# Three more groups of modulation columns summed on VectorE in a two-layer encoder kernel

## The diff under test

Groups 4, 9 and 13 join the groups that are summed on VectorE, which makes thirteen of sixteen. The first three FFNs now have four summed groups each. In the up steps VectorE still takes one unit. In down steps it takes two, until the 32 units are done in step 27. The fourth group has its accumulator over `h` in the first FFN of a layer, and over the position tables in the second, so the tables are loaded again for layer 1. Its partition sum lies in the last down step and its `select` behind it. In layer 1 the scale group of the first FFN now comes before its shift group. The three pair lists of the moved groups leave the up steps.

```diff
-ADA_GROUPS = [(0, 1), (0, 0)] + [(0, k) for k in range(2, 9)] + [(1, k) for k in range(9)]
+ADA_GROUPS = [(0, 1), (0, 0)] + [(0, k) for k in range(2, 9)] + [(1, 1), (1, 0)] + [(1, k) for k in range(2, 9)]
...
-SUMMED = {(0, 0): (3, 5, 6), (0, 1): (8, 10, 11), (1, 0): (12, 14, 15), (1, 1): (17,)}
-PAIR_STEPS = {2: (3, 6), 4: (12, 14), 9: (12, 15), 13: (12, 15)}
-FIRST_SUM, SUM_EVERY = 1, 8
-SUM_STEPS = (10, 18, 26)
+SUMMED = {(0, 0): (3, 4, 5, 6), (0, 1): (8, 9, 10, 11), (1, 0): (12, 13, 14, 15), (1, 1): (17,)}
+PAIR_STEPS = {2: (3, 6)}
+FIRST_SUM = 1
+SUM_STEPS = (10, 18, 25, 29)
...
-def sum_part(l, f, i):
-
-    part, k = divmod(i - FIRST_SUM, SUM_EVERY)
-    return (part, k) if i >= FIRST_SUM and part < len(SUMMED[l, f]) else None
+def sums_at(l, f, i):
+
+    if i < FIRST_SUM:
+        return []
+    units = [i - FIRST_SUM] if i < UP else [UP - FIRST_SUM + 2 * (i - UP) + j for j in range(2)]
+    return [divmod(u, 8) for u in units if u < 8 * len(SUMMED[l, f])]
...
 def loads_at(l, f, i):
 
-    out = []
-    now = sum_part(l, f, i - AHEAD)
-    if now:
-        out.append(8 * SUMMED[l, f][now[0]] + now[1])
+    out = [8 * SUMMED[l, f][part] + k for part, k in sums_at(l, f, i - AHEAD)]
     if i < UP + DOWN:
         pairs = pairs_at(l, f, i)
         late = pairs_at(l, f, UP + DOWN)
-        if late and i >= UP + DOWN - 3:
-            pairs = pairs + [late[i - UP - DOWN + 3]]
+        if i == UP + DOWN - 1:
+            pairs = pairs + late[:2]
     else:
-        pairs = pairs_at(l, f, i)[3:]
+        pairs = pairs_at(l, f, i)[2:]
...
+        acc_h = nc.alloc_sbuf_tensor_at("acc_h", [P, 2, 1024], F32, offset=h_at)
...
-        def acc_of(part, g):
-
+        def acc_of(f, part, g):
+
+            if part == 3:
+                return acc_h[:, g:g + 1, :] if f == 0 else tab[:, T_DC + 1024 * g:T_DC + 1024 * g + 1024].unsqueeze(1)
             if part == 2:
                 return acc_end[:, g:g + 1, :]
...
-                if l < 1:
-                    sp.dma_start(tab[:, T_DC:], tables[:, T_DC:]).then_inc(tab_landed, 16)
+                sp.dma_start(tab[:, T_DC:], tables[:, T_DC:]).then_inc(tab_landed, 16)
...
@@ tensor, first_up_step
                     if k == KB - 1 and sq0:
                         sum_squares(sq0, 0)
+                        if n == 3:
+                            select(SUMMED[0, 1][3])
...
@@ tensor, ffn
                 if f == 0:
+                    select(SUMMED[l, f][3])
                     late = pairs_at(l, f, UP + DOWN)
...
-                    wait_apart(pe, mod_taken, FFN_GROUPS[l, f][-1] + 1)
+                    wait_apart(pe, mod_taken, SUMMED[l, f][:3][-1] + 1)
...
@@ scalar, ffn
-                    for group in done_at(l, f, UP + m):
-                        copy_rows(group)
+                    if m < DOWN - 2:
+                        for group in done_at(l, f, UP + m):
+                            copy_rows(group)
                     if m < DOWN - 1:
                         tail_blocks(l, f, m)
+                    if m == DOWN - 2:
+                        for group in done_at(l, f, UP + m) + done_at(l, f, UP + m + 1):
+                            copy_rows(group)
...
@@ vector, ffn
-                    sum_unit(l, f, i, 0)
+                    for part, k in sums_at(l, f, i):
+                        sum_unit(l, f, part, k, 0)
...
-                if scales:
-                    shift_columns(l * 3 + 3)
...
-                    for g in range(2):
-                        sum_unit(l, f, UP + m, g)
+                    for part, k in sums_at(l, f, UP + m):
+                        for g in range(2):
+                            sum_unit(l, f, part, k, g)
+                        dve.drain()
                     for group in selects_at(l, f, UP + m):
                         take(group)
+                        if scales and group == SUMMED[l, f][2]:
+                            shift_columns(l * 3 + 3)
...
+                if f == 0:
+                    take(SUMMED[l, f][3])
...
                 else:
+                    take(SUMMED[0, 1][3])
                     rstd_of(l * 3)
```

More of the change, by code:

```diff
@@ L690, in ada_sums @@
                 for g in range(2):
-                    acc = acc_of(part, g)
+                    acc = acc_of(f, part, g)
                     cols = acc.shape[2]
@@ L1468, in split, with sum_unit @@
                         .then_inc(lo_ready, 1)
[L1470 to L1474, removed]
+            def sum_unit(l, f, part, k, g):
                 n = 8 * SUMMED[l, f][part] + k
@@ L1477, in sum_unit @@
                     dve.wait_ge(*ada_land(n))
-                acc, c = acc_of(part, g), silu_c[:, g * KB + k:g * KB + k + 1]
+                acc, c = acc_of(f, part, g), silu_c[:, g * KB + k:g * KB + k + 1]
                 unit = ada_slot(n)[:].rearrange("p (a b) -> p a b", b=acc.shape[2])
@@ L1600, in ffn @@
                     gate_scaled(l, s0 + i, 0, f, i)
-                    sum_unit(l, f, i, 0)
+                    for part, k in sums_at(l, f, i):
+                        sum_unit(l, f, part, k, 0)
                     gate_product(l, s0 + i, 0, f, i)
                     split(l, s0 + i + 2)
-                    sum_unit(l, f, i, 1)
+                    for part, k in sums_at(l, f, i):
+                        sum_unit(l, f, part, k, 1)
                     g_tail(l, f, i)
@@ L1625, in ffn @@
                         lam_last(l)
+                if f == 0:
+                    take(SUMMED[l, f][3])
             def params(l, i):
                 if i == 3:
-                    dve.wait_ge(tab_landed, 16)
+                    dve.wait_ge(tab_landed, 16 * l + 16)
                     dve.wait_ge(param_landed, 64 * l + 64)
```

## What the kernel has to compute

```python
def _layer(x, c, pos, l, w_ada, b_ada, g_norm, w_ff_up, w_ff_down, ...):
    mod = (jax.nn.silu(c) @ w_ada[l] + b_ada[l]).reshape(B, N_SUB, 3, D_MODEL)[:, :, :, None, :]

    def pre(t, i):
        return _rms_norm(t, g_norm[l, i]) * (1.0 + mod[:, i, 1]) + mod[:, i, 0]

    x = x + 0.5 * mod[:, 0, 2] * _swiglu(pre(x, 0), w_ff_up[l, 0], w_ff_down[l, 0])
    mix, k_new, v_new, s_new = _token_mix(pre(x, 1), ...)
    x = x + mod[:, 1, 2] * mix
    x = x + 0.5 * mod[:, 2, 2] * _swiglu(pre(x, 2), w_ff_up[l, 1], w_ff_down[l, 1])
    return x, k_new, v_new, s_new
```

## The kernel as it stood

| what | value |
|---|---|
| median of 3 runs | 1343.86 us (1342.54 to 1344.3) |
| the profiled execution: its own time | 1342.07 us |
| the profiled execution: its span | 1340.0 us |
| PE busy | 1318.1 us (98%) |
| DVE busy | 964.8 us (72%) |
| ACT busy | 571.5 us (43%) |
| share of PE in the chain that ended last | 94% |
| share of DVE in that chain | 2% |
| L679 (`ada_pair`) in that chain | 1.6% |
| L695 (`ada_sums`) in that chain | 0.7% |
| granted TensorE clock | 1.00 of full speed in all slices |

### Its profile

How to read it: one execution, slowest core, us unless ns; L and a number is a source line. 1 busy time by engine, 2 the same in 40 slices (tenths; PEclk the granted TensorE clock), 3 DMA queues, 4 the chain that set the end, 5 groups by cost and what they waited for, 6 DMA issues and landing times.

```text
span 1340.0 us, 22787 instructions
## 1 busy us (share of the span) xinstructions
PE 1318.1 (98%) x9175; PEld 1212.9 (91%) x9175; DVE 964.8 (72%) x1622; ACT 571.5 (43%) x976; POOL 101.3 (8%) x85
## 2 busy tenths in 40 slices
PE   6999999999999999999999999999999999999998
PEld 3999999977678999999999999999677799999998
DVE  3599888457676998888659988853777689956532
ACT  5334334334545543344334444523454554434431
POOL 1000000102102200000110000011030130000000
PEclk9999999999999999999999999999999999999999
DMA  9989878726323678868546797883452247645661
GB/s 337 300 264 285 253 217 238 237 79 209 134 95 103 191 232 266 277 201 245 146 133 210 246 300 220 236 238 114 166 186 95 96 134 235 204 135 149 185 162 40
DMA packets 323176, 261.05 MB, mean 195 GB/s; under 512 B 8305, under 2 KB 288449, under 8 KB 322945
## 3 DMA queue, kind: packets, MB, share of 16 engines
q1 hardware_dynamic: 321984, 256.47, 62.8%
q0 software_dynamic: 1088, 3.15, 0.6%
HBM read 255.12 MB, written 4.46 MB: 194 GB/s over the span
## 4 chain that ended last, share of the span: by engine, by line
PE 94%; DVE 2%; SPq 1%; DMA 1%; POOL 1%; DVEq 0%; issue 0%; ACT 0%; ACTq 0%
PE ps L657 24%; PE ps L659 24%; PE ps L658 24%; PE ps L889 4%; PE ps L852 3%; PE ps L894 3%; PE ps L890 3%; PE ps L679 2%; PE ps L819 1%; PE ps L915 1%; PE ps L695 1%; PE ps L772 1%; PE ps L771 1%; PE ps L776 1%; DMA first_raw<-in_w_ada 1%; SPq L545 1%
## 5 line engine op out<-in xcount | busy, mean ns | idle before, releaser
L1467 DVE TENSOR_TENSOR w_lo<-raw,w_hi 128x1024 fp32r<-128x1024 f32 (+1 forms) x304 | 386.9, 1313 | 50.4 <-ACT w_hi L1164 49.3
L657 PE MATMUL ps<-h_hi,w_hi 128*128 128x322 f32 x1344 | 419.4, 312 | 0.0
L659 PE MATMUL ps<-h_hi,w_lo 128*128 128x322 f32 x1344 | 417.2, 310 | 0.0
L658 PE MATMUL ps<-h_lo,w_hi 128*128 128x322 f32 x1344 | 416.4, 310 | 0.0
L1164 ACT ACTIVATE w_hi<-raw 128x1024 fp32r<-128x1024 f32 (+1 forms) x304 | 324.5, 1115 | 199.9 <-PE ps L659 183.3
L657 PEld LDWEIGHTS ps<-h_hi,w_hi 128*128 128x128 f32 x1344 | 253.4, 189 | 6.5 <-issue 4.4
L658 PEld LDWEIGHTS ps<-h_lo,w_hi 128*128 128x128 f32 x1344 | 254.3, 189 | 0.0
L659 PEld LDWEIGHTS ps<-h_hi,w_lo 128*128 128x128 f32 x1344 | 252.5, 188 | 0.0
L1228 ACT ACTIVATE t_buf<-t_buf,shift_w 128x256 f32<-128x256 f32 (+1 forms) x176 | 65.9, 422 | 370.1 <-DVE t_buf L1561 370.1
L657 PE MATMUL ps<-g_hi,w_hi 128*128 128x320 f32 x704 | 217.8, 309 | 0.0
L658 PE MATMUL ps<-g_lo,w_hi 128*128 128x320 f32 x704 | 217.2, 309 | 0.0
(11 more groups left out here) (198 smaller groups left out, 1476.2 us busy)
## 6 DMA issues: line engine op xcount, KB each, us to landing
raw<-in_w_ff_up SPq DMA_DIRECT2D x176, 512.0 KB, 5.3
ada_raw<-in_w_ada SPq DMA_DIRECT2D x134, 512.0 KB, 7.0
raw<-in_w_ff_down SPq DMA_DIRECT2D x64, 704.0 KB, 6.5
raw<-in_w_in SPq DMA_DIRECT2D x48, 512.0 KB, 4.2
raw<-in_w_out SPq DMA_DIRECT2D x16, 512.0 KB, 4.3
first_raw<-in_w_ada SPq DMA_DIRECT2D x10, 512.0 KB, 9.7
arena<-in_cache_k SPq DMA_DIRECT2D x2, 1024.0 KB, 6.7
cache_val<-in_cache_v SPq DMA_DIRECT2D x8, 256.0 KB, 5.6
```

Source lines behind the costliest of these rows:

```text
L657: pe.matmul(out, hi, mhi, start=start, stop=False)
L658: pe.matmul(out, hi, mlo, start=False, stop=False)
L659: return pe.matmul(out, lo, mhi, start=False, stop=stop)
L1467: dve.tensor_tensor(w_lo[s % 2][:, cols], raw[s % 2][:, cols], w_hi[s % 2][:, cols], ALU.subtract)\
```

## Forecast, written ahead of the run

The prediction took TensorE to bound the kernel in the FFNs, so every stop counts in full: three moved groups at 2 x 1.94 - 1.07 = 2.8 us save 8.4 us, 1343.9 - 8.4 = 1335.5 us, range 1333.5 to 1340.0 us.

## Timing with the edit

The kernel now needs 0.71% less time.

The kernel after takes 1333.7 us (median of 4 runs, 1332.99 to 1334.17), the kernel before 1343.8 us in the same comparison. The ratio is 0.9929, with a 95% interval of 0.9918 to 0.9941, which is 10.1 us less (7.9 to 11.0 us). The predicted time was 1335.5 us, a gain of 8.4 us. The two profiled executions differ by 8.4 us in their span, 1340.0 against 1331.6 us.

A forecast was written before the change was run, and what follows sets the result against it.

The forecast's parts named there:

- Both terms of the sum: In the FFNs, per moved group: two TensorE stops of 1.94 us saved, one partition sum of 1.07 us paid.
- VectorE's price: Down steps: a second unit needs 2.5 to 3.1 us more, so VectorE falls behind about 1 us a step.
- 5 us of slack: First FFN's down steps: VectorE's split ends at 231.0 us, TensorE wants it at about 236.1 us.
- The way it could have gone wrong: Doubled down steps of 11.5 us: VectorE 9 us behind, TensorE waits 4 us per FFN, 1347.5 us; slower: chance 0.04.

## Afterwards

### Why the prediction was right

**The main cause.** The time fell because TensorE, which has no gap in the FFNs, lost stops, that is, matmuls of the modulation product between the two halves of a step. A group of modulation columns that TensorE multiplies itself stops it twice for 1.84 us, and a group that VectorE sums stops it once for 0.97 us. With the six stops of the three moved groups put back alone, on data already on the chip, and everything else left as changed, the kernel took 1345.9 us instead of 1333.7 us: all of the gain was gone, plus the price of the three added sums. With these three sums left out it took 1330.5 us. Both terms of the sum are thus measured by themselves: 12.2 us saved, 3.2 us paid (the second with a spread of 2.5 us over its runs).

**The size.** The prediction took 2.8 us for each of three groups, 8.4 us, from the length of the stops and 0.1 us more for the matmul behind each. The trace gives 2.7, 3.3 and 2.5 us in the three FFNs, and the spans of the two profiled executions differ by 8.4 us. A stop put back cost 2.0 us where 1.94 was taken. The medians of the timed runs differ by 10.1 us (7.9 to 11.0 us); the kernel before scatters by 2.8 us from run to run (1341.9 to 1344.7 us in a second set, median 1342.9 us), and 8.4 us lies inside the interval. The 1.7 us between the two figures are not explained by anything in the profile.

**VectorE's price.** VectorE takes a second unit of `w_ada` in a down step, and splits the weights that TensorE needs next in the same step. The prediction said that it would fall about 1 us behind in such a step, inside 5 us of slack, and that TensorE would not see it. Its largest lag was 1.35 us, in the second FFN; the step in which most of it arose took VectorE 10.9 us against 9.7 us for a plain step of TensorE, and one step behind the largest lag it had caught up. With four of the five second units of each FFN left out, 29 us of the 60 us of added work, the kernel took 1333.9 us, the same time as the 1333.7 us with them. With all of them in, TensorE has no wait for a split. So the added VectorE work cost nothing that shows. The slack was in truth larger, about 6.6 us, since TensorE begins with the first half of a split and the prediction counted to the end of the second; that erred on the safe side.

**The way it could have gone wrong.** The prediction named it: a step with two units that takes VectorE 11.5 us would have eaten the slack and ended at 1347.5 us. In the step of the second FFN without a gap the work was 10.25 us. VectorE, being late, no longer waited for ScalarE, and only one of the four sums of the two units was lengthened. The figure of 11.5 us also held the scaling of `h`, which only one of the three FFNs does. The fear had the right shape. With the second unit summed twice, so the work of three units in a down step, VectorE needed 12.4 us for a step of the first FFN, TensorE waited 12.8 us in all for splits, and the kernel took 1352.6 us, slower than before the change.

**The late loads.** The prediction expected the tables that are loaded again for layer 1, and the parameters that now wait for the last down step, to land in time. They cost little if anything: the third FFN, which needs them, still gained 2.5 us, and the table of TensorE's waits lists none for them. One other late load was overlooked. The change also issues the loads of group 7 later, which TensorE multiplies behind the first FFN, and there TensorE waits 0.33 us for a unit, which it did not before. With the second units left out that wait was 1.10 us, and with the three sums left out there was none. So the kernel depends there on when a transfer lands; the prediction had this at nothing, and was right in size because it is small.

### What to carry to other kernels

When one engine has no gap, count what stands between its matmuls, stop by stop, and move it to an engine that only has to be in time. What that engine may take is set by its lag against its slack and not by its busy share: here a step may take it 10.9 us against TensorE's 9.7 us, because its result is wanted some 6.6 us later and it catches up in the steps behind. One more unit in each of five steps in a row, 12.4 us for a step, went over that edge and turned a gain of 9 to 10 us into a loss of 9 to 10 us.

### What the runs showed of the hardware

After a wait TensorE can run slower for a while. In the run with the work of three units in a down step, the granted clock after one wait of 2.07 us was 0.50 of full speed, the lower of its two levels (1.2 against 2.4 GHz), and twelve matmuls took 3.3 us instead of 1.8 us. After two other waits, of 2.65 and 2.52 us, it fell as well; after four more, of 0.7 to 2.2 us, it stayed at full speed. The Trainium skill, "TensorE: Matmul & The Clock Gate", Part 1, says that the clock has these two levels and that idleness brings the lower one; the trace agrees, with 0.50.

Two operations of a unit took VectorE 2.47 us in some down steps and 3.09 us in others. The longer ones overlap with an addition on GpSimd (in the kernel before one from 229.62 to 231.77 us, over the unit that begins at 230.96 us). With two units in the step only one of the four operations was lengthened, 5.67 us against 5.05 us. The Trainium skill, "SBUF — State Buffer", section "SBUF: two separate sides", says that a VectorE operation with two SBUF inputs and a GpSimd operation that reads SBUF exclude each other, and that the later one waits for the earlier to end. The trace fits that in the main: 0.81 us of overlap, and 0.62 us more for the VectorE operation; GpSimd's spans in a profile are rough.
